# First block: the late modulation units move from ahead of the turning and from two latent heads to the differential heads

## The chip, the cores and the metric

The kernel runs on one core of a Trainium2 chip. The metric is the device time of one execution in microseconds; the runs of a kernel are summed up by their median. The trace shows one profiled execution, and its times are counted from the start of its span. The engines are TensorE (PE in the rows; PEld are its weight loads), VectorE (DVE), ScalarE (ACT), GpSimd (POOL, nearly unused here) and SyncE (SP), which issues the loads of weights.

## The reference

Two transformer blocks follow one another: a first one with adaptive modulation, two kinds of attention and a mixture of experts, and a second one of two hybrid layers, which the change doesn't touch. What matters of the first:

```python
mod = jnp.einsum('bd,de->be', jax.nn.silu(c), w_ada[l]) + b_ada[l]
sh1, sc1, g1, sh2, sc2, g2 = [m[:, None, :] for m in jnp.split(mod, 6, axis=-1)]
h = _rms(x, norm1_g[l]) * (1.0 + sc1) + sh1
proj = h @ w_in[l]
c_q, c_kv, k_pe, dq, dk, dv = jnp.split(proj, IN_SPLITS, axis=-1)
o_mla = _mla(c_q, c_kv, k_pe, positions, ...)          # 8 latent heads
o_diff = _diff_attn(dq, dk, dv, positions, rel_bias, ...)  # 4 differential heads, two maps each
x = x + g1 * (jnp.concatenate([o_mla, o_diff], axis=-1) @ w_o[l])
h2 = _rms(x, norm2_g[l]) * (1.0 + sc2) + sh2
x = x + g2 * _hmoe(h2, ...)
```

`sh1` and `sc1` are needed before the input projection; `g1`, `sh2`, `sc2` and `g2` only after the attention. There are 256 tokens and a model width of 1024. All is float32.

## The kernel before

Weights come in units of up to 1 MB (128 partitions by 2048 floats). The first block has 40 of them in one fixed order: modulation units 0 to 7 (units 0 to 7 of the list), seven input units, two of the queries' and one of the keys' and values' up-projection, two more input units, modulation units 8 to 23 (units 20 to 35 of the list), and four output units (36 to 39). They go through a ring of six slots (`SLOTS = 6`): `load` (line 1490) lets SyncE wait, before it loads unit u, until TensorE has done the last product of unit u - 6, and SyncE issues strictly in the order of the list. The names `slot` (five of the slots) and `spare` (the sixth) in the rows are these.

A modulation unit is one step, `ada_rows(u)` (line 1552): 32 small matmul calls, 64 passes in the trace at L1563, which leave 256 columns of `mod` in half of the bank `single`. Two units with even and odd number share that bank, so an even unit from 10 on waits until VectorE has read the pair before it. `read_ada(u)` (line 2354) is that reading: VectorE waits for both units of the pair, then a product (L2351) and a sum (L2358).

Around the change the work of the first block stands like this on TensorE (`first_tensor`): the input products; the turning of queries and keys (32 transposes at L1630, after VectorE has normalised the rows, L2468 the last of it); then a loop over 16 maps of scores, eight of latent heads and two for each of the four differential heads. `scores(i)` (L1700, L1701) runs two maps ahead. Once per head comes `more_ada`, which takes the next modulation units off a list, then `turn` (three transposes of the probabilities, L1709), then `mix` of the head before (L1721 to L1723 for latent heads, L1731 to L1733 for differential ones). Heads are counted 0 to 7 (latent) and 8 to 11 (differential); maps 8 and 9 belong to head 8, maps 14 and 15 to head 11. VectorE shifts the scores and takes row maxima (L2483, L2486), ScalarE takes exponentials (L2179), VectorE divides by the sums (L2494 and L2498) and, at the second map of a differential head, forms the weighted difference (L2504), on which that head's `turn` waits. ScalarE copies the turned probabilities (L2189), and after a differential head's mix it takes squares (L2203) and copies the output (L2204).

The loop's order on ScalarE holds one thing more. `mix_out` rounds the first two output units to their high parts, `weights_high` (L2062), right behind the mixes of heads 8 and 9:

```python
        if d < 2:
            weights_high(W_IN + d)
```

In ScalarE's order that is ahead of the exponentials of maps 13 and 14 for the first output unit, and ahead of map 15's for the second. `weights_high` waits until the unit has landed. VectorE forms the low part (`weights_low`, L2365) behind maps 13 and 15. After the loop follow the output products (L1843) on the first two output units, the turning of the differential outputs (L1630), the output projection, and then the experts.

The order of all engines is written out by hand; no scheduler moves anything.

Of the kernel before, what the change touches and what calls it, by code (L numbers as in the profile page):

```python
# [58 lines left out]
class Own:  # L59
# [5 lines left out]
    def tick(self, ins, signal):  # L65
        ins.then_inc(signal.sem, 1)
        signal.n += 1
        self.last = (signal, signal.n)
        return ins
# [1371 lines left out]
ADA_UNITS = 6 * D // UNIT_COLS  # L1441
ADA_TILE = 32
ADA_EARLY = [0, 4, 1, 5, 2, 6, 3, 7]
ADA_PAIR_BEHIND = {1: 10, 3: 12, 5: 14, 7: 16, 11: 18, 15: 20}
W_IN = 9
LATENTS_TURNED, DIFF_TURNED, HEADS_TURNED = 3, 3 + 2, 3 + 2 + 8

# [85 lines left out]
def first_tensor(pe, nc, m, s, first):  # L1533
# [21 lines left out]
    def ada_rows(u):  # L1555

        w = weights(first.ada[u])
        if u >= 10 and u % 2 == 0:
            pe.wait_ge(s.ada_read.sem, (u - 10) // 2 + 1)
        for k in range(KT):  # L1560
            unit = w[:, k * UNIT_COLS:(k + 1) * UNIT_COLS].rearrange("p (a b) -> p a b", a=2)
            for j in range(0, 128, ADA_TILE):
                ins = nc.tensor.matmul(m.ada_part(u)[j:j + ADA_TILE, :].rearrange("p (a b) -> p a b", a=2),  # L1563
                                       m.silu_c[:, k:k + 1].to_broadcast([128, ADA_TILE]), unit[:, :, j:j + ADA_TILE],
                                       start=(k == 0), stop=(k == KT - 1), skip_group_check=True)
        tick(ins, s.gemm_first)
# [3 lines left out]
    def more_ada(n):  # L1570
        for _ in range(n):
            ada_rows(rest.pop(0))
# [42 lines left out]
    def w_in_unit(i):  # L1615
        for b in range(2):
            w_in_part(i, b, free_bank(), range(KT))
# [48 lines left out]
    turn_diff(0, m.dq_tok)  # L1666
    turn_diff(1, m.dk_tok)
    w_in_unit(8)
    more_ada(2)


    for n in range(8):
# [13 lines left out]
    def scores(i):  # L1686

        if i == 0:
            pe.wait_ge(s.q_read.sem, 4)
            pe.wait_ge(s.k_read.sem, 4)  # L1690
            pe.wait_ge(s.bank_read.sem, 26)
        if i >= 3:
            pe.wait_ge(s.scores_read.sem, i - 2)
        if i < MLA_HEADS:
            q, k = m.qt[:, i, :], m.kt[:, i, :]
        else:
            h, r = (i - MLA_HEADS) // 2, DIFF_D * (i % 2)
            q, k = m.dqt[r:r + DIFF_D, h, :], m.dkt[r:r + DIFF_D, h, :]
        out = m.gemm[i % 3]
        nc.tensor.matmul(out[:, 0:128], q[:, 0:128], k[:, 0:128], start=True, stop=True)  # L1700
        tick(nc.tensor.matmul(out[:, 128:384], q[:, 128:256], k[:, 0:256], start=True, stop=True), s.scored)  # L1701

    def turn(n):

        pe.wait_ge(s.probs_ready.sem, n + 1)
        if n >= 2:
            pe.wait_ge(s.probs_turned.sem, n - 1)
        for j in range(3):
            ins = nc.tensor.transpose(m.quad[:, 512 * (n % 2) + 128 * j:512 * (n % 2) + 128 * j + 128], m.probs_of(n)[:, 128 * j:128 * j + 128], m.ident)  # L1709
        tick(ins, s.turned1)  # L1710

    def mix(n):

        pe.wait_ge(s.probs_turned.sem, n + 1)
        p = m.pt[:, n % 2, :]
        if n < MLA_HEADS:
            j, r, v = n // 2, MLA_V * (n % 2), lambda b: m.v1[:, b, MLA_V * n:MLA_V * n + MLA_V]
            out = m.quad[r:r + MLA_V, 1024 + 512 * (j % 2):1024 + 512 * (j % 2) + SEQ]
            if j >= 2 and n % 2 == 0:
                pe.wait_ge(s.cat_low.sem, j - 1)  # L1720
            nc.tensor.matmul(out[:, 0:128], v(0), p[:, 0:128], start=True, stop=True)  # L1721
            nc.tensor.matmul(out[:, 128:256], v(0), p[:, 128:256], start=True, stop=False)
            tick(nc.tensor.matmul(out[:, 128:256], v(1), p[:, 256:384], start=False, stop=True), s.mixed1)  # L1723
        else:
            d = n - MLA_HEADS
            if d < 2:
                pe.wait_ge(s.cat_low.sem, d + 3)
            else:
                pe.wait_ge(s.diff_out_read.sem, d - 1)
            out, v = m.quad[:, 1024 + 512 * (d % 2):1024 + 512 * (d % 2) + SEQ], lambda b: m.dv[:, b, DIFF_V * d:DIFF_V * d + DIFF_V]  # L1730
            nc.tensor.matmul(out[:, 0:128], p[:, 0:128], v(0), start=True, stop=True)  # L1731
            nc.tensor.matmul(out[:, 128:256], p[:, 128:256], v(0), start=True, stop=False)
            tick(nc.tensor.matmul(out[:, 128:256], p[:, 256:384], v(1), start=False, stop=True), s.mixed1)  # L1733
# [3 lines left out]
    heads = 0  # L1737
    for i in range(ITEMS):
        if i + 2 < ITEMS:
            scores(i + 2)  # L1740
        if i < MLA_HEADS or i % 2:
            more_ada(1)
            turn(heads)
            if heads:
                mix(heads - 1)
            heads += 1
# [502 lines left out]
def first_vector(v, nc, m, s, first):  # L2249
# [99 lines left out]
    def diagonal(bank, out, signal):  # L2349

        tick(tt(out, bank[:, 0:4 * ADA_TILE].rearrange("p (a b) -> p a b", b=ADA_TILE), m.folded.unsqueeze(1).to_broadcast([128, 4, ADA_TILE]), ALU.mult), signal)  # L2351
        settle()

    def read_ada(u):

        v.wait_ge(s.gemm_first.sem, index["ada", u + 1] + 1)
        diagonal(m.single[:, :], m.diagonal_late, s.ada_read)
        tick(red(m.mod[:, 2 * u:2 * u + 4], m.diagonal_late, AX_X, ALU.add), s.dve1_step)  # L2358
# [52 lines left out]
    def rope(first_half, second_half, waves, out_first, out_second, to):  # L2411
# [5 lines left out]
        else:  # L2417
# [49 lines left out]
    tick(tt(keys, keys, root.unsqueeze(2).to_broadcast([128, 16, MLA_NOPE]), ALU.mult), s.dve1_step)  # L2467
    tick(tt(m.k_tok.rearrange("p b (h d) -> p b h d", d=MLA_QK)[:, :, :, MLA_NOPE:], m.kpe.unsqueeze(2).to_broadcast([128, 2, MLA_HEADS, MLA_ROPE]),  # L2468
            root.rearrange("p (b h) -> p b h", b=2).unsqueeze(3).to_broadcast([128, 2, MLA_HEADS, MLA_ROPE]), ALU.mult), s.rows_normed)
    read_ada(8)  # L2470
    for pair in range(4):
        v.wait_ge(s.rows_turned.sem, DIFF_TURNED + 2 * pair + 2)
        at = 512 + 1024 * (pair % 2)
# [14 lines left out]
    def normalise(i):  # L2488
        v.wait_ge(s.exps_ready.sem, i + 1)
        link(nc.vector.reciprocal(m.sums[:, i % 4, :], m.sums[:, i % 4, :]))  # L2490
        p = m.probs[:, i % 4, :]
        if i < MLA_HEADS:
            for q, (a, b) in enumerate(((0, 128), (128, 384))):
                tick(ts(p[:, a:b], p[:, a:b], m.sums[:, i % 4, q:q + 1], None, ALU.mult), s.probs_ready if q else s.dve1_step)  # L2494
            return
        if i % 2 == 0:
            for q, (a, b) in enumerate(((0, 128), (128, 384))):
                tick(ts(p[:, a:b], p[:, a:b], m.sums[:, i % 4, q:q + 1], None, ALU.mult), s.dve1_step)  # L2498
            return

        link(ts(m.sums[:, i % 4, :], m.sums[:, i % 4, :], m.lam[:, 4:5], -1.0, ALU.mult, ALU.mult))
        first_map = m.probs[:, (i - 1) % 4, :]
        for q, (a, b) in enumerate(((0, 128), (128, 384))):
            tick(stt(first_map[:, a:b], p[:, a:b], m.sums[:, i % 4, q:q + 1], first_map[:, a:b], ALU.mult, ALU.add), s.probs_ready if q else s.dve1_step)  # L2504
# [7 lines left out]
    for i in range(ITEMS):  # L2512
        if i + 1 < ITEMS:
            shift_scores(i + 1)
        normalise(i)
        if i in ADA_PAIR_BEHIND:
            read_ada(ADA_PAIR_BEHIND[i])
        if i in (3, 5, 7, 9):
# [698 lines left out]
```

## Time and profile before

| | us |
|---|---|
| median of 3 runs | 2280.62 (2280.6 to 2282.38) |
| the profiled execution | 2279.69 |
| its span | 2277.9 |
| from the last input product to the first scores (114.60 to 121.04) | 6.44 |
| latent heads, transposes of head 0 to those of head 7 (125.04 to 146.76) | 21.72 |
| differential heads, to the output products (147.24 to 176.97) | 29.73 |

Over the span TensorE is busy 96%, VectorE 69%, ScalarE 52%; the chain of waits that ended last is TensorE's for 91%. A share over the whole span mixes stages that have different limits; the first block's attention is 62 us of 2278, so it has to be read by itself, from the stage's own rows. In the chain of waits a row is a piece of time and the work it is put down to; "issue" is time in which nothing waited for is seen. In a timeline the bracket at the end of a row is the idle time before it and what ended it.

### The profile page before, as it was taken

Reading aid. Unit: us, or ns where it says so; the run is one execution under the profiler, and the core shown is the slowest. Engines: PE = TensorE matmul, PEld = TensorE weight load, DVE = VectorE, ACT = ScalarE, POOL = GpSimd, SP = SyncE. Lnnn points to the kernel's source line nnn. Section 1 sums busy time; section 2 is a strip of 40 time slices with the busy share of each in tenths; the row PEclk is TensorE's granted clock in tenths of the full one; section 3 lists DMA queues with packets and bytes.
Section 4 is the critical chain, followed back from the end, with each engine's and each line's share of the span. In section 5 each row is a group of like instructions: output and inputs, shape, how many; then the busy total and the mean of one; then the engine's idle time right before and its main releaser. Section 6 shows DMA issues by size and latency. Waiting matters only on the chain.

```text
span 2277.9 us, 39445 instructions
## 1 busy us (share of the span) xinstructions
PE 2188.7 (96%) x17106; PEld 2057.9 (90%) x17106; DVE 1569.6 (69%) x1943; ACT 1183.5 (52%) x1405; POOL 0.2 (0%) x4
## 2 busy tenths in 40 slices
PE   7988999999899999999998999799999999998997
PEld 7867888888799999999998999799999999998997
DVE  7966899999695677445556774795676446656764
ACT  3554677777453644435755444453644446755442
POOL 0000000000000000000000000000000000000000
PEclk8998999999999999999999999899999999999999
DMA  8473699999354544434243544354444444343552
GB/s 336 166 262 134 243 373 374 371 369 373 130 183 148 188 151 167 141 140 164 98 145 129 179 169 153 136 179 156 180 167 167 148 153 144 111 166 139 187 184 84
DMA packets 64317, 432.14 MB, mean 190 GB/s; under 512 B 7792, under 2 KB 11024, under 8 KB 13712
## 3 DMA queue, kind: packets, MB, share of 16 engines
q1 hardware_dynamic: 64144, 429.61, 52.1%
q8 instruction: 135, 2.21, 0.4%
q14 instruction: 38, 0.31, 0.0%
HBM read 428.50 MB, written 1.08 MB: 189 GB/s over the span
## 4 chain that ended last, share of the span: by engine, by line
PE 91%; DVE 6%; ACT 2%; issue 1%; DMA 0%; SPq 0%; DVEq 0%; ACTq 0%
PE banks L1843 63%; PE banks L1861 10%; PE quad L1861 5%; PE quad L552 1%; PE single L565 1%; PE quad L516 1%; PE quad L452 1%; DVE slot_rounded L998 1%; DVE area_y L2331 1%; PE quad L555 1%; PE quad L500 1%; PE quad L1591 1%; PE quad L540 1%; PE single L1563 1%; DVE slot_rounded L2365 0%
## 5 line engine op out<-in xcount | busy, mean ns | idle before, releaser
L1843 PE MATMUL banks<-spare_rounded,slot_rounded 128*128 128x272 f32 (+1 forms) x2176 | 624.1, 287 | 0.0
L1843 PE MATMUL banks<-spare_rounded,area_y_rounded 128*128 128x272 f32 (+1 forms) x1504 | 438.5, 292 | 15.1 <-DVE hn_rounded L987 13.1
L1843 PE MATMUL banks<-area_x_rounded,slot_rounded 128*128 128x272 f32 (+1 forms) x1568 | 446.7, 285 | 0.0
L1843 PE MATMUL banks<-hn_rounded,area_y_rounded 128*128 128x272 f32 (+1 forms) x1504 | 431.7, 287 | 0.0
L1843 PEld LDWEIGHTS banks<-spare_rounded,slot_rounded 128*128 128x128 f32 x2176 | 412.7, 190 | 0.0
L998 DVE TENSOR_TENSOR slot_rounded<-slot,area_y_rounded 128x2048 fp32r<-128x2048 f32 x118 | 269.6, 2289 | 161.4 <-ACT area_y_rounded L650 161.4
L1843 PEld LDWEIGHTS banks<-spare_rounded,area_y_rounded 128*128 128x128 f32 x1504 | 285.7, 190 | 17.5 <-DVE hn_rounded L987 14.0
L1843 PEld LDWEIGHTS banks<-area_x_rounded,slot_rounded 128*128 128x128 f32 x1568 | 296.9, 189 | 0.0
L1843 PEld LDWEIGHTS banks<-hn_rounded,area_y_rounded 128*128 128x128 f32 x1504 | 285.4, 190 | 0.1
L650 ACT ACTIVATE area_y_rounded<-slot 128x2048 fp32r<-128x2048 f32 x118 | 223.7, 1906 | 32.8 <-PE banks L1843 32.8
L998 DVE TENSOR_TENSOR slot_rounded<-slot,area_x_rounded 128x2048 fp32r<-128x2048 f32 x52 | 119.0, 2292 | 93.2 <-ACT area_x_rounded L650 93.0
L1843 PE MATMUL banks<-spare_rounded,area_x_rounded 128*128 128x272 f32 (+1 forms) x608 | 175.6, 289 | 0.0
L1843 PE MATMUL banks<-hn_rounded,area_x_rounded 128*128 128x272 f32 (+1 forms) x608 | 173.5, 285 | 0.0
L650 ACT ACTIVATE area_x_rounded<-slot 128x2048 fp32r<-128x2048 f32 x52 | 99.4, 1912 | 111.8 <-PE banks L1843 111.8
L1843 PE MATMUL banks<-area_x_rounded,yb_rounded 128*128 128x272 f32 (+1 forms) x352 | 102.6, 292 | 13.2 <-DVE hn_rounded L1303 13.2
L1843 PEld LDWEIGHTS banks<-spare_rounded,area_x_rounded 128*128 128x128 f32 x608 | 114.5, 188 | 0.4
L1843 PEld LDWEIGHTS banks<-hn_rounded,area_x_rounded 128*128 128x128 f32 x608 | 114.3, 188 | 0.1
L1843 PE MATMUL banks<-area_x_rounded,ya_rounded 128*128 128x272 f32 (+1 forms) x384 | 110.0, 287 | 1.4 <-DVE area_y L1324 1.4
L1843 PE MATMUL banks<-area_x_rounded,area_y_rounded 128*128 128x272 f32 (+1 forms) x384 | 110.5, 288 | 0.0
L1843 PE MATMUL banks<-area_x_rounded,merged_rounded 128*128 128x272 f32 (+1 forms) x352 | 100.4, 285 | 0.1
L1277 DVE TENSOR_TENSOR slot_rounded<-slot,merged_rounded 128x2048 fp32r<-128x2048 f32 x22 | 50.4, 2293 | 49.3 <-ACT merged_rounded L905 49.3
L1843 PE MATMUL banks<-hn_rounded,yb_rounded 128*128 128x272 f32 (+1 forms) x288 | 83.4, 290 | 0.0
(550 smaller groups left out, 5071.2 us busy)
## 6 DMA issues: line engine op xcount, KB each, us to landing
slot<-in_units_second SPq DMA_DIRECT2D x236, 1024.0 KB, 4.8
slot<-in_units_moe SPq DMA_DIRECT2D x100, 1024.0 KB, 4.9
slot<-in_units_first SPq DMA_DIRECT2D x32, 1024.0 KB, 5.7
spare<-in_units_moe SPq DMA_DIRECT2D x20, 1024.0 KB, 5.1
spare<-in_units_first SPq DMA_DIRECT2D x6, 1024.0 KB, 6.1
slot<-in_units_second SPq DMA_DIRECT2D x8, 768.0 KB, 4.2
merged<-acs_rows SPq DMA_DIRECT2D x4, 544.0 KB, 5.2
slot<-in_units_first SPq DMA_DIRECT2D x2, 576.0 KB, 3.9
```

The costliest lines, as they stand in the source:

```text
L452: ins = nc.tensor.matmul(m.quad[64 * i:64 * i + 64, at + max(t0, q0):at + T], m.xdt[0:n, b, 64 * (h + i):64 * (h + i) + 64], keyed[i][b], ...
L500: ins = nc.tensor.matmul(out[b], m.rk[:, 2 * h + i, t0:t0 + n], m.rq[:, 2 * h + i, max(t0, q0):T], start=(i == 0), stop=(i == 1))
L516: ins = nc.tensor.matmul(m.quad[:, at + max(t0, q0):at + T], m.rv[0:n, b, 256 * h + 128 * e:256 * h + 128 * e + 128], keyed[b], start=(b = ...
L540: ins = nc.tensor.matmul(out[b], m.sk[:, h, t0:t0 + n], m.sq[:, h, max(t0, q0):T], start=True, stop=True)
L552: ins = nc.tensor.matmul(out[b], m.later[0:n, 0:n], gap[b], start=True, stop=(b == 2))
L555: ins = nc.tensor.matmul(out[b][:, first - max(t0, q0):], m.ones[0:rows, 0:n], gap[after], start=False, stop=(after == 2))
L565: ins = nc.tensor.matmul(m.single[:, max(t0, q0):T], m.sv[0:n, b, 128 * h:128 * h + 128], keyed[b], start=(b == 0), stop=(b == 2))
L650: tick(f(m.mixer_high[n], m.slots[slot][:, :], ACT.Copy), s.mix_high)
L998: tt(m.slots_low[slot][:, :], m.slots[slot][:, :], m.mixer_high[n].bitcast(F32), ALU.subtract).then_inc(s.mix_low.sem, 1)
L1277: tick(tt(m.slots_low[slot][:, 0:size], m.slots[slot][:, 0:size], m.high[n % 3][:, 0:size].bitcast(F32), ALU.subtract), s.weight_low)
L1843: ins = nc.tensor.matmul(out, weights[w], x[a], start=start and i == 0, stop=stop and i == 2, **kw)
L1861: ins = nc.tensor.matmul(out, x[a], w[b], start=first and i == 0, stop=last and i == 2, **kw)
```

## The change

The order of units 8 to 23 stays, and so does every one of their matmuls. What changes is beside which work they stand. Before: two ahead of the turning (units 8 and 9), one beside each of the twelve heads (10 to 21), one after the loop (22) and one beside the output products (23). After: none ahead of the turning; none beside heads 0 and 4, one beside each of the other six latent heads (8 to 13); two beside each differential head (14 to 21); 22 and 23 as before. VectorE's readings of the pairs move with them.

```diff
-ADA_PAIR_BEHIND = {1: 10, 3: 12, 5: 14, 7: 16, 11: 18, 15: 20}
+ADA_BESIDE = (0, 1, 1, 1, 0, 1, 1, 1, 2, 2, 2, 2)
+ADA_PAIR_BEHIND = {2: 8, 5: 10, 7: 12, 9: 14, 11: 16, 13: 18, 15: 20}
...
     w_in_unit(8)
-    more_ada(2)
...
         if i < MLA_HEADS or i % 2:
-            more_ada(1)
+            more_ada(ADA_BESIDE[heads])
             turn(heads)
...
-    read_ada(8)
     for pair in range(4):
         v.wait_ge(s.rows_turned.sem, DIFF_TURNED + 2 * pair + 2)
```

TensorE at the turning, a row being a line, an operation, output<-inputs and a count (`single<-slot,work` with x32 is one modulation unit, L1630 the turning); before:

```order
L1843 MATMUL banks<-th_rounded,hn_rounded 128x256
L1563 MATMUL single<-slot,work 32x64 x64
L1630 MATMUL quad<-const_sb,area_x 96x128 x32
L1700 MATMUL banks<-yb,th 128x128
L1701 MATMUL banks<-yb,th 128x256
```

and after (up to here the changed file's line numbers are one higher):

```order
L1843 MATMUL banks<-th_rounded,hn_rounded 128x256
L1631 MATMUL quad<-const_sb,area_x 96x128 x32
L1700 MATMUL banks<-yb,th 128x128
L1701 MATMUL banks<-yb,th 128x256
```

The two units between the last input product and the turning are gone. The next two pieces are TensorE's in the differential heads, with the ring's slots numbered: unit 18 and, later, output unit 36 use `slot0`, units 19 and 37 `slot1`. Before, from the scores' end of head 8 to that of head 9, with transposes (L1709) and mix (L1721 to L1723) between:

```order
L1563 MATMUL single<-slot0,work 32x64 x32
L1709 MATMUL quad<-const_sb,area_y 128x128 x3
L1721 MATMUL quad<-work,area_y 64x128
L1722 MATMUL quad<-work,area_y 64x128
L1723 MATMUL quad<-work,area_y 64x128
L1700 MATMUL banks<-merged 128x128
L1701 MATMUL banks<-merged 128x256
L1700 MATMUL banks<-merged 128x128
L1701 MATMUL banks<-merged 128x256
L1563 MATMUL single<-slot1,work 32x64 x32
```

After, unit 18 stands two heads later and unit 19 one, behind head 9's transposes, the mix of head 8 (L1731 to L1733) and the scores of maps 14 and 15, side by side ahead of head 10's transposes:

```order
L1709 MATMUL quad<-const_sb,area_y 128x128 x3
L1731 MATMUL quad<-area_x,work 128x128
L1732 MATMUL quad<-area_x,work 128x128
L1733 MATMUL quad<-area_x,work 128x128
L1700 MATMUL banks<-merged 128x128
L1701 MATMUL banks<-merged 128x256
L1700 MATMUL banks<-merged 128x128
L1701 MATMUL banks<-merged 128x256
L1564 MATMUL single<-slot0,work 32x64 x32
L1564 MATMUL single<-slot1,work 32x64 x32
L1709 MATMUL quad<-const_sb,area_y 128x128 x3
```

Unit 18 has moved from ahead of head 8's transposes to ahead of head 10's. ScalarE's order of instructions is the same in both kernels; its part around the rounding of the first output unit (L2062), between the squares and the copy of head 8's output and the exponentials of maps 13 and 14, is:

```order
L2203 ACTIVATE work<-quad 128x128 x2
L2204 ACTIVATE ya<-quad 128x2x128
L2062 ACTIVATE area_x_rounded_55<-slot0 128x2048
L2179 ACTIVATE area_y,work<-area_y,work 128x128
L2179 ACTIVATE area_y,work<-area_y,work 128x256
L2179 ACTIVATE area_y,work<-area_y,work 128x128
```

Nothing moves here. SyncE's list of loads keeps its order too; what each load waits for moves with the units.

## Rows read from the trace of the kernel before

**Rows 1.** Busy time by stage (latent, differential heads): stretch, length, engines, clock, DMA.

```profile
125.04:147.24 22.20, 21.88 (x537) 16.56 (x537) 14.55 (x52) 11.40 (x40) 0.00 (x0) 1.00 0.93 332
147.24:176.97 29.73, 20.54 (x395) 16.68 (x395) 20.88 (x58) 17.16 (x53) 0.00 (x0) 0.77 0.52 180
```

**Rows 2.** Chain of waits, 114 to 182 us: start, duration, what it is put down to.

```profile
114.60 1.92 PE single L1563 x128
...
133.59 0.48 PE quad L1709 x3
...
134.87 0.42 PE banks L1700 x2
...
135.72 1.03 PE single L1563 x64
136.75 0.48 PE quad L1709 x3
...
165.59 0.55 PE quad L1709 x3
...
172.32 0.55 PE quad L1709 x3
...
180.82 0.60 PE quad L1630 x4
```

**Rows 3.** Timeline of all engines, turning to head 4: start, duration, engine, line, instruction.

```profile
113.27 0.69 DVE L2468 TENSOR_TENSOR area_x<-work 128x512 f32<-128x512 f32 x1
...
125.04 0.55 PE L1709 MATMUL quad<-const_sb,area_y 128*128 128x128 f32 x3 [0.76 <-DVE area_y L2494]
...
133.66 0.29 DVE L2351 TENSOR_TENSOR work<-single,work 128x128 f32<-128x128 f32 x1 [2.17 <-PE single L1563]
...
135.82 0.55 DVE L2494 TENSOR_SCALAR area_y<-area_y,work 128x128 f32<-128x128 f32 x2
```

**Rows 4.** Timeline of TensorE, heads 8 to 10.

```profile
148.04 0.50 PE L1700 MATMUL banks<-merged 64*128 64x128 f32 x4
...
148.90 1.10 PE L1563 MATMUL single<-slot,work 128*32 128x64 f32 x64
151.88 0.55 PE L1709 MATMUL quad<-const_sb,area_y 128*128 128x128 f32 x3 [1.88 <-DVE area_y L2504]
...
153.82 0.81 PE L1700 MATMUL banks<-merged 64*128 64x128 f32 x4
...
158.82 0.58 PE L1709 MATMUL quad<-const_sb,area_y 128*128 128x128 f32 x3 [2.16 <-DVE area_y L2504]
...
160.62 0.81 PE L1700 MATMUL banks<-merged 64*128 64x128 f32 x4
...
162.21 1.26 PE L1563 MATMUL single<-slot,work 128*32 128x64 f32 x64
```

**Rows 5.** Timeline of ScalarE behind head 8's mix.

```profile
160.73 0.28 ACT L2203 ACTIVATE work<-quad 128x128 f32<-128x128 f32 x1 [0.80 <-PE quad L1733]
...
161.51 1.92 ACT L2062 ACTIVATE area_x_rounded<-slot 128x2048 fp32r<-128x2048 f32 x1
163.31 0.41 ACT L2179 ACTIVATE area_y<-area_y,work 128x128 f32<-128x128 f32 x1
```

**Rows 6.** Timeline of SyncE's queue: the loads into slots of units 18 and 19.

```profile
150.06 0.33 SPq L1494 DMA_DIRECT2D slot<-in_units_first  x1
...
156.74 0.33 SPq L1494 DMA_DIRECT2D slot<-in_units_first  x1
```

**Rows 7.** DMA traffic while the second output unit loads; columns as in rows 1.

```profile
157.50:161.00 3.50, 2.18 (x12) 1.96 (x13) 3.33 (x13) 1.75 (x8) 0.00 (x0) 0.74 0.88 300
161.00:163.20 2.20, 2.20 (x67) 1.55 (x68) 0.92 (x4) 2.20 (x6) 0.00 (x0) 0.63 0.03 7
```

**Rows 8.** Granted clock (PEclk) behind two idles of TensorE; columns as in rows 1.

```profile
152.50:155.50 3.00, 3.00 (x18) 2.02 (x22) 1.12 (x4) 0.83 (x2) 0.00 (x0) 0.50 0.58 240
...
78.80:81.00 2.20, 0.03 (x1) 0.01 (x1) 2.20 (x2) 2.18 (x5) 0.00 (x0) 1.00 0.47 89
```

## The prediction

> **What bounds the kernel now.** The page's chain of waits gives 91% of the span to TensorE, but a share over the span says nothing on a change that moves sixteen short groups of instructions between 114 and 181 us, so I cut that stretch by stage first. In the stage of the latent heads TensorE is busy 21.88 of 22.20 us; in the stage of the differential heads 20.54 of 29.73 us, at a mean granted clock of 0.77 [rows 1]. The first stage is bound by TensorE, the second by a round trip between engines. The chain of waits then shows what the sixteen late modulation units cost where they stand: two of them take 1.92 us on the chain right ahead of the turning, and in the latent heads each takes 1.03 us of a period of 3.16 us (133.59 to 136.75), all of it TensorE's [rows 2]. In the differential heads the timeline shows one unit per head and then TensorE waiting 1.88 and 2.16 us for VectorE's last weighting of probabilities (L2504) [rows 4]. So the order taken alone looks like a gift: work leaves a full stage and goes into a waiting one. What it must be held against is the ring of six weight slots: a unit's products free the slot into which SyncE loads the sixth unit after it. The output weights' first unit (unit 36) goes into the slot of modulation unit 18 (unit 30). The reader is to see in [rows 4, 6] that unit 18 ran at 148.90 us and its slot was reloaded from 150.06 us, and in [rows 5] that ScalarE rounded the load at 161.51 us, some seven microseconds after it can have landed.
>
> **The front.** The two units ahead of the turning go: minus 1.92 us [rows 2]. What they covered: the turning needs the normalised key rows, whose last instruction ends at 113.27 + 0.69 = 113.96 us [rows 3], before the 114.60 us at which it may now start. VectorE's reading of the pair goes from there too; it was off the chain. Nothing else is late, so I keep all of 1.92 us.
>
> **Head 0.** Its unit goes as well, and brings nothing: after it TensorE still waited 0.76 us for head 0's probabilities [rows 3]. That wait becomes about 1.8 us (1.03 + 0.76). It costs nothing by itself; what the clock makes of it is a rival below.
>
> **Head 4.** Its unit lay on the full engine: up to 1.03 us. The cover: head 4's probabilities were ready at 135.82 + 0.55 = 136.37 us [rows 3], 0.38 us before they were taken at 136.75 us [rows 2]. If VectorE stayed where it is, only 0.38 us would be gained; but VectorE itself had waited 2.17 us for unit 13 just ahead [rows 3], a reading that the new table takes from this place. I take 1.03 us, lower end 0.38 us. Heads 1 to 3 and 5 to 7 keep one unit each.
>
> **Heads 8 and 9.** The second unit lies in the wait of 1.88 and 2.16 us [rows 4] and fits at the higher clock (1.03 us). What it can bring is the clock: after 1.88 us of idle ahead of head 8's transposes [rows 4] the granted clock was 0.50, the lower of its two levels (1.2 of 2.4 GHz) [rows 8], and from those transposes to the scores took 153.82 - 151.88 = 1.94 us where a latent head takes 134.87 - 133.59 = 1.28 us [rows 2, 4]. If the clock holds, 0.66 us of the head's 6.94 us goes; if not, nothing. I take 0.3 us. Head 9's transposes, at 158.82 us before, then start at 158.82 - 1.92 - 1.03 - 0.3 = 155.6 us.
>
> **The output weights.** Here the change pays back. Units 14 to 17 now stand beside heads 8 and 9, so unit 18 comes two heads later: behind head 9's transposes, its mix of head 8 and the scores of the last two maps. From the transposes to the end of unit 18 that is 1.28 us (transposes and mix, [rows 2]) + 0.86 us (two scores, 148.04 to 148.90, [rows 4]) + 1.03 us = 3.17 us at the higher clock. At the lower it is 1.80 us (158.82 to 160.62) + 1.59 us (160.62 to 162.21, [rows 4]) + twice 1.03 us = 5.45 us. Both are near, since idles of 1.88 us with the clock falling and of 2.2 us without stand in [rows 4, 8]; I take the middle, 4.3 us. Unit 18 thus ends at 159.9 us (158.8 to 161.0). SyncE issues 0.13 us later (149.93 to 150.06, [rows 4, 6]), and one such load, alone on the queues, took from 156.74 to 161.0 us, 4.26 us [rows 6, 7]. The load is there at 164.3 us.
>
> Who waits: ScalarE. Its order is unchanged, and the rounding of that unit stands behind the squares of head 8's mix and ahead of the exponentials of maps 13 and 14. ScalarE arrives 0.8 us after the mix (160.73 to 161.51, [rows 5]), at 155.6 + 1.28 + 0.8 = 157.7 us, and stands for 6.6 us. Behind it are those exponentials, behind them VectorE's normalising of map 13 and TensorE's transposes of head 10: in [rows 5] the exponential starts at 163.31 us, as soon as the rounding is over. So the rounding starts at 164.3 instead of 161.51 us: plus 2.8 us, although everything ahead of it came 3.25 us earlier. The ends: all terms at their good values (clock up, gains 1.92 + 1.03 + 0.66) give 162.8 us, plus 1.3; all at their poor ones (head 4 at 0.38, no gain in heads 8 and 9, lower clock) 166.4 us, plus 4.9. I keep 2.8 us.
>
> **From the rounding on.** Before, 180.82 - 161.51 = 19.31 us pass until the turning of the differential outputs [rows 2, 5]. The chain is the same after. TensorE has now idled over 5 us when head 10's transposes come, so they start at the lower clock: before, only what followed them did. That is up to 0.5 us more. Head 11's two units fit even then: 1.80 us of transposes and mix and 2 x 2.06 us are 5.9 of the 6.73 us from head 10's transposes to head 11's (165.59 to 172.32, [rows 2]). They may keep the clock up for what follows, head 11's transposes and mix (1.80 - 1.28 us) and unit 22 (1.03 us): up to 1.5 us back. I take plus 0.2 us, ends minus 1.5 and plus 0.5. VectorE's read of a pair now stands between map 13 and the low half of the output weights; 0.6 us, beside ScalarE's second rounding. The second output unit is loaded right behind the first and needed one head later; units 22 and 23 and the expert weights keep their distance to what surrounds them, so the rest of the kernel moves as one piece.
>
> **The sum.** -1.92 - 1.03 - 0.3 = -3.25 us ahead of head 9; +6.0 us from there to the rounding (8.7 us instead of 161.51 - 158.82 = 2.69 us); +0.2 us behind it: **+3.0 us**, between -0.2 and +5.4 us. The profiled execution, 2279.69 us, would be 2282.7 us. The median of the runs lies 0.93 us above it, 2280.62 us; predicted: **2283.6 us**.
>
> **Rivals.** *The clock holds.* The second unit leaves TensorE about 1 us of idle in heads 8 and 9, shorter than the idles of [rows 4] after which it fell; then the good ends hold together: +1.3 - 1.5 = -0.2 us, 2280.4 us. Against it: ScalarE's wait opens a longer idle in head 10, whatever was filled before. The Trainium skill (TensorE: Matmul & The Clock Gate, Why this matters for your kernels) asks to keep idle gaps between bursts of matmuls short so that the clock stays up; by it the time is this rival's 2280.4 us if the fill of heads 8 and 9 is what counts. The trace agrees in part: the lower clock follows the idles of 1.88 and 2.16 us in [rows 4], and doesn't follow the one of 2.2 us in [rows 8]; no run here shows a filled head yet.
>
> *The clock falls at head 0 as well.* The idle of 1.8 us ahead of head 0's transposes is about the 1.88 us after which the clock was 0.50 for 3 us [rows 4, 8], and what follows there is the full stage, where half of those 3 us is lost: +1.5 us. With unit 18 at the lower clock throughout (+1.1 us) this is 3.0 + 1.5 + 1.1 = +5.6 us, 2286.2 us, slower. Against it: 2.2 us of idle at 78.8 us left the clock at 1.00 [rows 8], and there is slack in heads 0 and 1. It decides from the clock granted between head 0's transposes and head 2's.
>
> *The load is hidden after all.* If the output weights came before ScalarE did, the gains would stand alone: -3.25 - 1.5 = -4.75 us, 2275.9 us. For that unit 18 would have to end 6.5 us earlier, before head 9's transposes, and the order of the changed program puts it behind them. Nearly excluded; the same goes for the change not doing what it says, as the order on each engine shows the units where the words put them.
>
> **How the numbers follow.** Forecast (a wait for the output weights that outweighs the gains, 0 to +4.5 us) 0.66; clock holds 0.12; clock falls at head 0 too 0.18; load hidden 0.04. About 0.2% (4.6 us) is what a measurement of this kernel can tell from no change, so the first two count as no change, the third as slower, the fourth as faster: 0.04, 0.78, 0.18. The range takes in the clock rival at the low end and the slower one at the high end: 2280.0 to 2287.0 us.
>
> **What would show it.** In the profile after: the turning straight behind the last input products; one head of 2.1 us among the latent ones; on ScalarE at L2062 an idle of 5 to 8 us that a DMA ended, and behind it head 10's transposes with the longest wait of TensorE in this stage; L2062 starting 1.3 to 4.9 us later than 161.51 us. The prediction is wrong if that idle is absent or under 3 us, if the granted clock falls among the latent heads, or if the distance from the differential outputs' turning to the end of the span changes by more than 2 us.

## The result and the profile after

The changed kernel takes 2287.11 us (median of 22 runs) where the kernel before, beside it on the same chip, takes 2283.28 us (22 runs). The ratio is 1.0020, with a 95% interval of 1.0012 to 1.0028: slower by about 4.6 us, which is just what the prediction took for the least that can be told from no change. One execution of the kernel before took 7485.66 us and is left out of the ratio; the medians as they stand differ by 3.83 us. The forecast was 3.0 us slower, but built on a median of three runs, 2280.62 us, which 22 runs put 2.66 us higher. So the predicted 2283.6 us and the upper end of 2287.0 us were both too low; the same forecast on 2283.28 us would have been 2286.3 us, and the upper end 2289.7 us. The profiled execution after took 2285.48 us, its span 2283.7 us, against the 2277.9 us of the span before.

The chain of waits of the kernel after (start, duration, what it is put down to) holds nearly every step of the prediction:

```profile
113.68 3.07 PE quad L1631 x28
...
122.05 0.55 PE quad L1709 x3
...
153.41 0.55 PE quad L1709 x3
...
156.40 0.94 issue
157.33 0.43 PE single L1564 x14
157.78 6.72 DMA slot<-in_units_first
164.52 0.02 ACT area_x_rounded L2062
...
168.61 0.90 PE quad L1709 x3
...
184.08 0.60 PE quad L1631 x4
```

The turning (L1631) stands straight behind the input products; before, two units stood there [rows 2]. The long entry is new: 6.72 us of chain that are a DMA. Who stands for it is in the timelines of TensorE and of ScalarE (start, duration, engine, line, instruction, idle ahead of it and what ended it):

```profile
122.05 0.55 PE L1709 MATMUL quad<-const_sb,area_y 128*128 128x128 f32 x3 [1.79 <-DVE area_y L2493]
...
130.54 0.55 PE L1709 MATMUL quad<-const_sb,area_y 128*128 128x128 f32 x3
...
132.58 0.49 PE L1709 MATMUL quad<-const_sb,area_y 128*128 128x128 f32 x3
...
151.96 0.99 PE L1564 MATMUL single<-spare,work 128*32 128x64 f32 x56 [1.48 <-issue]
...
157.33 1.31 PE L1564 MATMUL single<-slot,work 128*32 128x64 f32 x75 [0.94 <-issue]
168.61 0.90 PE L1709 MATMUL quad<-const_sb,area_y 128*128 128x128 f32 x3 [9.97 <-DVE area_y L2503]
```

```profile
155.18 0.38 ACT L2204 ACTIVATE ya<-quad 128x256 f32<-128x256 f32 x1
164.52 1.91 ACT L2062 ACTIVATE area_x_rounded<-slot 128x2048 fp32r<-128x2048 f32 x1 [8.96 <-DMA slot<-in_units_first]
166.34 0.39 ACT L2179 ACTIVATE area_y<-area_y,work 128x128 f32<-128x128 f32 x1
```

ScalarE is done with the squares of head 8's mix and stands 8.96 us for the output weights' first unit, where before it started at once [rows 5]; head 10's transposes have TensorE's longest wait here, 9.97 us, against 2.16 us ahead of head 9's in [rows 4]. Head 4 lasts 2.04 us (130.54 to 132.58). Two rows are of a kind that the prediction had not: TensorE pausing 1.48 and 0.94 us in the middle of a unit, put down to "issue", which means that it waited for nothing that the profile shows.

From SyncE's side, the queue (timeline) and the issues by size (the last number is the median time from issue to landing, of issues between 157.5 and 160 us):

```profile
157.78 16.24 SPq L1495 DMA_DIRECT2D slot<-in_units_first  x4
```

```profile
slot<-in_units_first SPq DMA_DIRECT2D x2, 1024.0 KB, 7.6
```

Units 18 and 19 stand side by side, free two slots within a microsecond, and two loads go out together. The 7.6 us are the median of the two: the first landed 6.7 us after its issue, as the chain has it, and the second 8.5 us. Neither had the queues to itself: a 1 MB load into `spare`, issued at 153.01 us, took 7.6 us and so was under way until 160.6 us.

### The profile page after: what moved, and what is told of

Same layout as the page of the kernel before. It is cut to its first block, busy times and chain, and to the rows that moved or that the text cites. A ratio compares the mean times of both kernels' runs of the same rounds, so it can differ in the third digit from the quotient of the medians.

```text
span 2283.7 us, 39445 instructions
## 1 busy us (share of the span) xinstructions
PE 2187.8 (96%) x17106; PEld 2057.8 (90%) x17106; DVE 1570.4 (69%) x1943; ACT 1183.5 (52%) x1405; POOL 0.2 (0%) x4
## 4 chain that ended last, share of the span: by engine, by line
PE 90%; DVE 6%; ACT 2%; issue 1%; DMA 1%; SPq 0%; ACTq 0%; DVEq 0%
PE banks L1843 63%; PE banks L1861 10%; PE quad L1861 5%; PE quad L552 1%; PE single L565 1%; PE quad L516 1%; PE quad L452 1%; DVE slot_rounded L998 1%; DVE area_y L2331 1%; PE quad L555 1%; PE quad L500 1%; PE quad L1592 1%; PE quad L540 1%; DVE slot_rounded L2365 0%; ACT area_y_rounded L650 0%
```

## Experiments

All ratios are against the kernel before, run beside on the same chip (33 to 35 runs), with their 95% interval. "Stalls" are the idles of TensorE within modulation units 8 to 23 that end in "issue".

**The changed kernel again**, unchanged, for a second trace.

> The changed kernel once more, untouched. Theory W (the time goes into ScalarE's wait for the first output unit): again 3 to 5 us over the kernel before, an idle of 8 to 10 us ahead of the first output unit's rounding (L2062), and the distance from the turning of the differential outputs to the end of the span as before, 2097 us. Rival C (the clock at the start of the experts' products loses it): the two stretches at 1.2 GHz behind 243 us, worth 3.2 us in the first profile, stand there again, and a profile without them has no loss.

2288.63 us, 1.0029 [1.0020, 1.0039]. ScalarE's wait is there again (9.51 us, the chain's load 7.0 us). So are the stalls, 0.93 and 1.21 us, in the same two heads. From the turning of the differential outputs to the end 2099.55 us pass, not the 2097 us expected: the rival's two stretches at a lower clock are there again (7.34 and 12.58 us at L1861, taken up below). New is the clock at head 0. TensorE's timeline there, and the busy times of the two stretches around it (stretch, length, engines, then PEclk, DMA share, GB/s):

```profile
124.01 0.55 PE L1709 MATMUL quad<-const_sb,area_y 128*128 128x128 f32 x3 [1.79 <-DVE area_y L2493]
...
125.56 1.94 PE L1564 MATMUL single<-slot,work 128*32 128x64 f32 x64
127.42 0.85 PE L1709 MATMUL quad<-const_sb,area_y 128*128 128x128 f32 x3
```

```profile
120.00:124.00 4.00, 2.20 (x12) 1.72 (x12) 2.95 (x10) 2.40 (x8) 0.00 (x0) 1.00 0.00 0
124.00:127.50 3.50, 3.49 (x72) 2.67 (x73) 3.36 (x12) 1.77 (x7) 0.00 (x0) 0.60 0.02 5
```

Behind the same idle of 1.79 us the granted clock averages 0.60 for 3.5 us (0.50 is the lower of the two levels, 1.2 GHz), and a unit takes 1.94 us where it took 1.10 us. This is the prediction's rival of the clock at head 0. In the first trace after, the clock stayed at 1.00 there.

**Unit 18 in its old place.** None ahead of the turning, two beside heads 0 and 7, one beside each other.

```
+ADA_BESIDE = (2, 1, 1, 1, 1, 1, 1, 2, 1, 1, 1, 1)
+ADA_PAIR_BEHIND = {0: 8, 2: 10, 4: 12, 6: 14, 7: 16, 11: 18, 15: 20}
```

> No unit ahead of the turning, two beside head 0, two beside head 7, one beside every other head: the front's two units are gone as in the change, but units 18 to 21 stand where they stood before. Theory W: no wait at L2062; 1.9 us gained in the front, 0.3 us lost in head 0 and 1.0 us in head 7, so 0.6 us faster than before, within -2 and +1. If moving units off the front is itself what costs (rival: the later start of the ring), 3 to 5 us slower as the change.

2286.99 us, 1.0022 [1.0013, 1.0031]: a miss. Nobody waits for the output weights here, and still the kernel is as slow as the changed one. Its trace shows another loss, among the full latent heads (TensorE's timeline, and the clock behind it):

```profile
145.14 0.44 PE L1564 MATMUL single<-slot,work 128*32 128x64 f32 x7 [2.50 <-issue]
145.51 0.90 PE L1709 MATMUL quad<-const_sb,area_y 128*128 128x128 f32 x3
```

```profile
144.00:148.00 4.00, 2.86 (x17) 2.03 (x17) 2.26 (x8) 0.57 (x2) 0.00 (x0) 0.61 0.59 195
148.00:152.00 4.00, 4.00 (x112) 3.35 (x116) 0.02 (x1) 1.18 (x5) 0.00 (x0) 0.54 0.45 186
```

A stall of 2.50 us inside a unit, and behind it 8 us mostly at the lower clock. So the wait was not the whole story, and the stalls needed a cause. The time is also what the recorded rival had, that taking units off the front is itself what costs. Against that rival stand the later runs without units at the front that are no slower than the kernel before; how much of this run's loss is the one stall in its trace stays open.

**One load after the other.** SyncE lets the first output unit land before it loads the second.

```
+        if u == first.w_o[1]:
+            before = first.w_o[0]
+            sp.wait_ge(m.landed_first[before % SLOTS].sem, 16 * (before // SLOTS + 1))
         load(u)
```

> The changed kernel, but SyncE issues the load of the second output unit only when the first has landed. Theory W with two loads sharing the DMA engines: the first lands 4.3 us after its issue instead of 6.7, its rounding starts 2.4 us earlier, the kernel is 2 to 2.5 us faster than the changed one and some 2 us slower than before. If the long landing has another cause (the queue's earlier loads), nothing changes: 4 us slower than before.

2289.40 us, 1.0021 [1.0011, 1.0031]: no gain, as the recorded rival (the queue's earlier loads) expected. ScalarE waits 8.40 us, and the load that now has no second beside it still takes 7.4 us. So the second load is not needed for a long landing. In SyncE's queue another 1 MB load, into `spare`, had gone out 4.05 us ahead; it took 7.6 us and was still under way.

```profile
162.50 0.72 SPq L1495 DMA_DIRECT2D spare<-in_units_first  x1
166.55 7.70 SPq L1495 DMA_DIRECT2D slot<-in_units_first  x2
```

```profile
slot<-in_units_first SPq DMA_DIRECT2D x1, 1024.0 KB, 7.4
```

**ScalarE rounds the first two output units one head later** (VectorE's low halves move with it).

```
-        if d < 2:
-            weights_high(W_IN + d)
+        if 1 <= d < 3:
+            weights_high(W_IN + d - 1)
...
```

> The changed kernel with the first two output units rounded one head later (behind the mixes of heads 9 and 10 instead of 8 and 9), their low halves behind map 15 and ahead of the third unit's. Theory W: ScalarE meets the load 6 us later, its wait shrinks from 9 to under 3 us, the kernel is 6 us faster than the changed one and 2 us faster than before. Rival C: the loss stays, 3 to 5 us slower than before.

2282.52 us, 0.9998 [0.9989, 1.0007]. The wait falls from some 9 us to 2.54 us, and 6.1 us of the changed kernel's time (2288.63 us beside it) are gone; the two units' order is as it was. But it only equals the kernel before, 2 us or more short of what was expected: the clock fell at head 0 here too (PEclk 0.57 from 126 to 130 us), and the stalls are there.

**The same later rounding in the kernel before**, as a control.

> The kernel before with the one edit that made the changed kernel 6 us faster: ScalarE rounds the first two output units one head later. Nothing waits for these loads in the kernel before. Theory (the edit pays only where ScalarE stands before a load that has not landed): within 1.5 us of the kernel before, 2281 to 2284 us. Rival (the later place is a gain by itself, whatever the modulation units' order): 2 us or more faster, under 2280.5 us; then the 6 us say little on the wait. Second rival (the later place itself costs, because VectorE's low halves now stand closer to their use): 2284.5 us or more; then the wait was worth more than 6 us.

2284.15 us, 1.0002 [0.9993, 1.0011]: no gain where nobody waits. So the 6 us of the last run are the wait's. The later place has a price of its own in the trace; VectorE's low half comes into the chain ahead of the output products:

```profile
183.48 0.75 DVE area_x_rounded L2538
184.23 2.21 DVE slot_rounded L2365
186.44 0.14 issue
186.57 3.06 PE banks L1843 x24
```

**Loads cut to an eighth, before and after.** Modulation units 12 to 23 move 128 KB in place of 1 MB; TensorE's instructions stay as many, and these modulations are wrong values.

```
-        size = first.units[u]
+        size = first.units[u] // (8 if 24 <= u < first.w_o[0] else 1)
...
-            unit = w[:, k * UNIT_COLS:(k + 1) * UNIT_COLS].rearrange("p (a b) -> p a b", a=2)
+            at = 0 if first.ada[u] >= 24 else k * UNIT_COLS
+            unit = w[:, at:at + UNIT_COLS].rearrange("p (a b) -> p a b", a=2)
```

> The kernel before, but the loads of modulation units 12 to 23 move an eighth of their bytes (128 KB in place of 1 MB; TensorE multiplies the same eighth again and again, as many instructions as ever; these modulations are therefore wrong values). The output weights' units are loaded whole. Theory (TensorE's stalls without a releaser come from what it shares with the weight loads): the one stall of 0.32 us goes, nothing else moves, within 1.5 us of the kernel before. Rival (the loads' bytes matter to this kernel elsewhere): over 2 us faster.

> The changed kernel with the same cut: modulation units 12 to 23 loaded to an eighth. Theory (stalls and late landing both come from the loads' traffic): no stall without a releaser over 0.3 us among the modulation units; unit 18 then ends some 2.4 us sooner (1.48 + 0.94 us of stalls go), the output unit's load has the queues nearly to itself, ScalarE's wait shrinks from 8.96 to 3 to 6 us, and the kernel is within 1.5 us of the thinned kernel before, where the full one is 4.6 us slower. Rival (the stalls come with the order of instructions, not with the bytes): stalls of 1 us or more stay, and it is 3 us or more slower than the thinned kernel before.

Before, thinned: 2281.99 us, 0.9996 [0.9988, 1.0005]. After, thinned: 2284.56 us, 1.0007 [0.9998, 1.0016]. In both traces not one stall among units 8 to 23 is left. In the thinned kernel after, units that had stalled run through, while the wait stays (TensorE's timeline of heads 9 and 10, then ScalarE's; L1565 is the units' line in this kernel, L2063 the rounding's):

```profile
152.75 1.10 PE L1565 MATMUL single<-slot,work 128*32 128x64 f32 x64
153.67 1.08 PE L1565 MATMUL single<-spare,work 128*32 128x64 f32 x64
...
158.91 1.99 PE L1565 MATMUL single<-slot,work 128*32 128x64 f32 x128
169.35 0.90 PE L1710 MATMUL quad<-const_sb,area_y 128*128 128x128 f32 x3 [8.45 <-DVE area_y L2504]
```

```profile
165.26 1.91 ACT L2063 ACTIVATE area_x_rounded<-slot 128x2048 fp32r<-128x2048 f32 x1 [6.21 <-DMA slot<-in_units_first]
```

Of the twelve traces with whole loads eleven hold stalls, and these two none: that ties the stalls to the weight loads' traffic. What TensorE shares with it may be the way of its instructions. They come through a queue of the same DMA engines (the profile's page lists an instruction queue, q8), and the kept traces bear on it: each of the 23 stalls in these eleven traces ends 1.3 to 1.6 us after the end of a 16 KB packet of that queue, though these packets start 3.4 to 9.4 us apart. That fits TensorE waiting for late instructions; what makes them late beside the loads no run here isolates. The wait was expected at 3 to 6 us and is 6.21 us. The first output unit landed 5.2 us after its issue, although the second still went out within a microsecond of it; with the 7.4 us of the load without a second, this says that the second load is not what made the landing long. At 2.6 us above its counterpart the thinned kernel misses the expected 1.5 us; the clock fell at head 0 here as well, and that is worth about 1.5 us (below).

**Unit 18 one head later, not two.** None at the front, one beside each latent head, two beside heads 8 and 9.

```
+ADA_BESIDE = (1, 1, 1, 1, 1, 1, 1, 1, 2, 2, 1, 1)
+ADA_PAIR_BEHIND = {1: 8, 3: 10, 5: 12, 7: 14, 9: 16, 11: 18, 15: 20}
```

> Another order: none ahead of the turning, one beside each latent head (heads 0 and 4 too), two beside heads 8 and 9, one beside heads 10 and 11. Unit 18 then ends one head later than in the kernel before, not two. Theory (the wait for the output weights is what the change cost): unit 18 ends at about 151.5 us, its load lands by 158.5 us, ScalarE comes at about 159.5 us and does not wait; the 1.92 us of the front stay gained: 2280 to 2281 us beside 2282.3 us. Rival (stalls and low-clock stretches eat what the front gives, as where unit 18 kept its place): 2283 to 2287 us although nobody waits for the load. Second rival (the load is late here too): an idle over 1 us ahead of L2062, ended by a DMA, and 2282 to 2284 us.

2283.99 us, 1.0003 [0.9993, 1.0012]: the time of the first rival. The load is in time but for 0.70 us; the front's 1.92 us are not to be seen in the time. TensorE's timeline holds one stall longer than the whole gain:

```profile
151.71 0.91 PE L1564 MATMUL single<-spare,work 128*32 128x64 f32 x39 [2.94 <-issue]
```

**Head 0 keeps its unit.** The changed kernel with one unit moved from head 7 to head 0; unit 18 stays where the change has put it.

```
+ADA_BESIDE = (1, 1, 1, 1, 0, 1, 1, 0, 2, 2, 2, 2)
+ADA_PAIR_BEHIND = {1: 8, 3: 10, 6: 12, 9: 14, 11: 16, 13: 18, 15: 20}
```

> The changed kernel with one unit moved: head 0 keeps its unit and head 7 has none (1,1,1,1,0,1,1,0,2,2,2,2); unit 18 stays where the changed kernel has it. Theory (the idle of 1.79 us that the change opens ahead of head 0's transposes lets the clock fall there in most executions): head 0 to head 1 takes 2.2 us, no granted clock under 0.95 between 115 and 135 us, and 1.5 to 2.6 us less than the changed kernel, 2284 to 2286 us; ScalarE still stands 6 us or more at L2062. Rival (the low clock among the first heads has nothing to do with head 0's unit): a stretch at 0.50 between 115 and 135 us here too, and the time of the changed kernel within 1 us.

2283.29 us, 1.0008 [0.9999, 1.0018]. By the ratios that is 2.7 to 4.8 us less than the changed kernel (1.0020 and 1.0029; the two were not run side by side), more than the 1.5 to 2.6 us expected. ScalarE still waits 6.85 us. The idle ahead of head 0's transposes is 0.76 us and the clock stays up behind it:

```profile
123.73 0.55 PE L1709 MATMUL quad<-const_sb,area_y 128*128 128x128 f32 x3 [0.76 <-DVE area_y L2493]
```

```profile
123.70:127.30 3.60, 3.56 (x81) 2.81 (x82) 2.88 (x10) 2.28 (x8) 0.00 (x0) 1.00 0.86 303
```

Over all traces: where head 0 is empty, the clock fell there in four of five (not in the first trace after), and heads 0 and 1 together then took 1.5 to 1.6 us more than the usual 2.17 + 3.16 us. Where head 0 has a unit, it fell in none of nine. This trace holds no stall, which may have helped its time.

**Head 0's unit and the later rounding together**: the table of the last run and the edit of the later rounding.

> The same with the first two output units rounded one head later on ScalarE. Theory (the wait for the output weights and the clock at head 0 are the two things that the change pays): 5 to 6 us less than the run without the later rounding, 1.5 to 2.5 us less than the changed order with later rounding alone: 2279 to 2281 us, faster than the kernel before by 2 us or more. Rival (TensorE's stalls beside the loads, and the clock behind them, take back whatever is saved): 2282 to 2284 us, no difference from the kernel before, with stalls of 1 to 3 us among units 14 to 19.

**The same with the two units of heads 8 to 11 apart**, one of them behind the scores of the head's first map:

```
-            more_ada(ADA_BESIDE[heads])
+            more_ada(min(ADA_BESIDE[heads], 1))
             turn(heads)
...
+        else:
+            more_ada(ADA_BESIDE[heads] - 1)
```

> The same as the last, but in heads 8 to 11 the two units stand apart: one behind the scores of the head's first map, one ahead of the head's transposes. Theory (a pair back to back uses up instructions and frees two loads at once, and that is when TensorE stalls): stalls without a releaser sum to under 1 us, and 0.5 to 2 us less than the run with pairs. Rival (the stalls come from the loads' traffic as a whole, whatever stands side by side): stalls of 1 us or more remain, the same time within 1 us; or slower by 1 us or more, if the unit between the two scores delays ScalarE's exponentials.

**The front's pair put back**, taken from heads 10 and 11, with the later rounding:

```
     w_in_unit(8)
+    more_ada(2)
...
+ADA_BESIDE = (1, 1, 1, 1, 0, 1, 1, 0, 2, 2, 1, 1)
...
```

> The pair ahead of the turning as in the kernel before, six units beside the latent heads (none at heads 4 and 7), two beside heads 8 and 9, one beside 10 and 11, and the later rounding. Against the run with head 0 kept and later rounding it tells what the front is worth. Theory (the front's 1.92 us are real work on the full engine): 1 to 2.5 us more than that run. Rival (there the queues are idle, so units at the front cost no stalls later): the same time or less, stalls under 1 us in all, and 2 us or more faster than the kernel before because heads 4 and 7 give 1.1 us each.

Together: 2280.17 us, 0.9990 [0.9981, 0.9999]. Units apart: 2279.88 us, 0.9990 [0.9981, 0.9999]. Front's pair back: 2280.20 us, 0.9992 [0.9983, 1.0001]. The first two beat both kernels, the kernel before by 2.3 to 2.6 us (medians of the same chip, 2282.49 us), though their intervals nearly reach 1. The later rounding gives 3.1 us on top of head 0's unit, not 5 to 6. Standing apart lowers the stalls of the one trace, 0.92 us against 2.68 us, but not the time. And putting the front's pair back costs nothing that these runs can tell: 2280.20 against 2280.17 us, where 1 to 2.5 us were expected. That does not price the front alone: unit 18 also comes one head sooner there, and ScalarE's wait of 2.24 us at L2062 is gone. That version's rival has the time right (the same as its sibling's, 2.3 us under the kernel before by the medians, 1.8 us by the ratio), but not the reason: its trace has 2.82 us of stalls, not under 1 us.

## Why the prediction was wrong where it was

The steps in the first trace after, against the trace before. **The front**: minus 1.92 us, as forecast. **Head 0**: the wait became 1.79 us (1.8 forecast), and head 0 to head 1 took as long as ever. **Head 4**: 2.04 us for 3.16 us, minus 1.12 us (1.03 forecast). **Heads 8 and 9**: from head 8's transposes to head 9's 6.28 us for 6.94 us, minus 0.66 us with the clock up (minus 0.3 forecast), and that although 1.48 us of stall lie in it. That the fill kept the clock up is not shown. The kernel before with the later rounding has one unit per head and the same idle of 1.88 us, and there too head 9's transposes follow 6.27 us behind head 8's, as they do after 6.28 us in the thinned kernel before:

```profile
152.67 0.55 PE L1709 MATMUL quad<-const_sb,area_y 128*128 128x128 f32 x3 [1.88 <-DVE area_y L2504]
...
158.94 0.90 PE L1709 MATMUL quad<-const_sb,area_y 128*128 128x128 f32 x3 [3.04 <-DVE area_y L2504]
```

Not forecast: minus 0.6 us between heads 6 and 7, where the kernel before had a stall of 0.32 us.

**The output weights** are the step that failed in size. From head 9's transposes to the end of unit 18 the forecast had 4.3 us; it took 157.78 - 153.41 = 4.37 us. That is luck: the clock was up, for which the forecast had 3.17 us, and a stall of 0.94 us, which it had not, made most of the rest. It is the landing that was wrong: 4.39 us with the issue, against 6.72 us on the chain. From the transposes to the rounding it was 11.11 us (8.7 forecast, 2.69 before): plus 8.42 us and not 6.0.

Two faults met. The 4.26 us were read off the end of the traffic [rows 7], of the second output unit's load, which had the queues to itself, and even that one took 4.9 us from issue to landing; the first unit's own load in the same trace, issued at 150.06 us [rows 6], took 5.6 us, so that it lay ready 5.9 us before ScalarE rounded it and not "some seven". And the forecast took the load to be alone. After the change one load is still under way ahead of it and the second output unit's goes out behind it; the forecast noted the latter ("loaded right behind the first") and priced neither. The 5.2 us of the thinned kernel (a second behind, no whole load ahead) and the 7.4 us of the run that loads one after the other (none behind, one ahead) point to the load ahead. That it is the reason is not isolated: in the kernel before one was ahead too, until 153.4 us, and the load took 5.6 us. The page of the kernel before had the better number, in its list of DMA issues (the last number is us to landing, over all 32 issues):

```profile
slot<-in_units_first SPq DMA_DIRECT2D x32, 1024.0 KB, 5.7
```

With this 5.7 us the forecast of plus 3.0 us would have been 3.0 + 5.7 + 0.13 - 4.39 = 4.4 us, and with the 6.72 us that it took 5.3 us: on either side of the 4.6 us that were measured. The rest of the miss is the time to start from, 2.66 us too low.

**Behind the rounding**: 184.08 - 164.52 = 19.56 us to the turning of the differential outputs, 19.31 us before: plus 0.25 us (0.2 forecast). So the stretch that the change touches, from the last input product to the turning of the differential outputs, takes 70.40 us (113.68 to 184.08) where it took 66.22 us (114.60 to 180.82): plus 4.18 us for the 3.0 us forecast, since larger gains hid part of the mis-sized landing. **From there to the end** the trace has 2.54 us more, and more than 2 us was named as a sign of a wrong prediction. The chain at the experts' start shows where, after and then before:

```profile
243.34 7.33 PE banks L1861 x24
...
253.35 12.59 PE banks L1861 x48
```

```profile
240.41 5.74 PE banks L1861 x24
...
248.83 10.99 PE banks L1861 x48
```

These are 1.59 and 1.60 us, the same instructions at a lower clock: PEclk is 0.79 from 240 to 248 us and 0.88 from 248 to 262 us after, 1.00 in both before. The order of the units alone isn't the cause. The kernel before with the later rounding alone shows 0.79 and 0.88 as well, and the changed order with head 0's unit shows 1.00 and 1.00 with 5.74 and 11.00 us; twelve of all fourteen traces have at least one of the two stretches long. Ahead of the turning, where the code is the same, the trace after is 0.92 us sooner (113.68 for 114.60 us). So the 5.8 us between the two profiled spans are 4.18 + 2.54 - 0.92 us, and no trace shows the last two to be the change's.

**The rivals.** *The clock falls at head 0 as well* (0.18) was nearest to the truth: 1.5 us were forecast for it, and 1.5 to 1.6 us are what the traces show when it happens. A clock falling among the latent heads was also named as a sign of a wrong prediction, and all traces with an empty head 0 but the first have it. The rival's further 1.1 us, for unit 18 at the lower clock, did not come in the first trace. It should have had more than 0.18: 2.2 us of idle that left the clock up [rows 8] were taken as a reason against it, one row against another of 1.88 us that spoke for it. The Trainium skill's rule (TensorE: Matmul & The Clock Gate, Why this matters for your kernels), to keep gaps between bursts of matmuls short, asks for what head 0 bears out: emptied, with an idle of 1.79 us, it saw the clock fall in four traces of five. The gap that the rule warns of is longer than these 1.79 us, and the measurement decides. Heads 8 and 9 don't decide it: filled, the clock stayed at 1.00 in the changed kernel, but two traces with one unit per head were as quick there. *The clock holds* was half right: it held in heads 8 and 9, and 0.66 us went, but ScalarE's wait then opened the longer idle, as was said against it. *The load is hidden after all* did not happen.

What the prediction lacked altogether is the stalls. The trace before has a single one of 0.32 us; the other traces with whole loads hold 0 to 3.8 us of them, at places that differ with the order, and for one order too: with head 0's unit kept there is none, and with the later rounding added, which leaves TensorE's order as it is, 2.68 us. The thinned loads tie them to the traffic; what decides where they fall stays open. So does why the front's 1.92 us cannot be found in any kernel's time, though the traces have it. That stalls and the clock behind them take it back fits the runs with unit 18 one head later and in its old place, but is argued and not shown. The loads' later start may have a part in it, which no run isolates: with no unit at the front to free a slot, the DMA engines stand idle from 118 to 122 us in the first trace after (a share of 0.00, before 0.98), and what was loaded then has to be loaded later.

## What to carry to other kernels

Before work is moved, ask what its end releases: here a unit's products free the slot of a load that another engine needs two heads later, and the wait for it costs 3 to 6 us, as much as the move gained or more. Take a load's price from its time from issue to landing, with the loads that the new order has under way ahead of it, and not from the traffic of one that ran alone. Take the time to start from out of enough runs: the median of three was 2.66 us off that of 22, nearly the size of the forecast. Look at more than one trace before a clock that stayed up is put down to a change. And work that fills an idle of its engine isn't always free to take away: it may be what holds the clock up for the full stage behind it.

## What had not been expected of the hardware

TensorE stalls up to 2.94 us in the middle of a run of matmuls, waiting for nothing that the profile shows; with the 1 MB loads of units 12 to 23 cut to 128 KB the stalls among the late units were gone in both kernels, and each of the 23 in the other traces ended 1.3 to 1.6 us behind a packet of the instruction queue. An idle of 1.79 us was followed by the lower clock in four traces of five, which cost 1.5 to 1.6 us, while in nine traces with a unit in that place it never fell there. And a 1 MB load took 4.9 us to land with the queues to itself, while the two output loads of the first trace after took 6.7 and 8.5 us.
